# Expert stage: residual in token order, selection matrix stationary, last norm row by row

**Trace summary.** One profiled execution on the slowest core, in us unless ns is written; L12 is line 12 of the kernel. 1 busy time (PEld: TensorE's weight loads), 2 busy tenths in 40 slices (PEclk: granted clock), 3 DMA queues, 4 the chain that ended last, 5 costly groups with the idle time before them and its releaser, 6 DMA issues. The chain is left out here.

```text
span 3610.6 us, 38410 instructions
## 1 busy us (share of the span) xinstructions
PE 3367.5 (93%) x14592; PEld 2308.6 (64%) x14592; DVE 1615.0 (45%) x2304; ACT 662.6 (18%) x1059; POOL 310.8 (9%) x240
## 2 busy tenths in 40 slices
PE   6999987899998999987899997998969998899998
PEld 5888844588887888844488885745744443434342
DVE  4665365466646665356366635343335001311112
ACT  1111015111102111015111103323542000100001
POOL 2110000111100111000111101001220000000000
PEclk8999998999999999998999998899989999899999
DMA  5443221343323433221244321222112233799995
GB/s 131 116 114 93 76 57 30 82 116 90 102 94 82 107 97 99 78 59 35 82 103 101 105 88 30 83 71 63 42 47 76 70 99 123 305 409 410 410 409 238
DMA packets 490115, 453.19 MB, mean 126 GB/s; under 512 B 33995, under 2 KB 438782, under 8 KB 489757
## 3 DMA queue, kind: packets, MB, share of 16 engines
q1 hardware_dynamic: 487920, 449.97, 39.2%
q10 hardware_dynamic: 1452, 1.67, 0.4%
q0 software_dynamic: 640, 0.15, 0.0%
HBM read 445.96 MB, written 5.77 MB: 125 GB/s over the span
## 5 line engine op out<-in xcount | busy, mean ns | idle before, releaser
L457 PE MATMUL psum<-arena 128*128 128x256 f32 x7392 | 1622.2, 381 | 20.3 <-DVE arena L806 20.3
L457 PEld LDWEIGHTS psum<-arena 128*128 128x128 f32 x7392 | 1403.5, 190 | 221.5 <-issue 23.1
L871 DVE TENSOR_TENSOR arena<-arena 128x512 f32<-128x512 f32 (+2 forms) x152 | 96.8, 637 | 607.7 <-PE psum L457 577.9
L2149 PE MATMUL psum<-arena 128*64 128x512 f32 x1536 | 344.2, 598 | 0.8 <-ACT arena L2258 0.8
L354 POOL TENSOR_TENSOR arena<-arena 128x1024 f32<-128x1024 f32 x96 | 180.7, 1904 | 1044.4 <-DVE arena L861 999.3
L695 ACT COPY arena<-psum 128x256 f32<-128x256 f32 x104 | 38.9, 374 | 1182.1 <-PE psum L457 1182.1
L2149 PEld LDWEIGHTS psum<-arena 128*64 128x64 f32 x1536 | 106.8, 136 | 230.9 <-issue 229.9
L1386 PE MATMUL psum<-arena 128*128 128x512 f32 (+1 forms) x576 | 216.8, 537 | 12.6 <-ACT arena L1602 6.5
L1578 PE MATMUL psum<-arena 128*128 128x512 f32 x512 | 220.3, 591 | 0.0
L567 PE MATMUL psum<-arena 128*128 128x512 f32 x416 | 187.4, 608 | 9.8 <-DVE arena L1013 6.2
L2365 DVE SCALAR_TENSOR_TENSOR arena<-psum,arena 128x512 f32<-128x512 f32 x64 | 48.1, 751 | 330.3 <-PE psum L2159 330.0
(11 more groups left out here) (394 smaller groups left out, 2907.1 us busy)
## 6 DMA issues: line engine op xcount, KB each, us to landing
arena<-in_w_gate_dram SPq DMA_DIRECT2D x64, 1024.0 KB, 14.3
arena<-in_w_up_dram SPq DMA_DIRECT2D x64, 1024.0 KB, 14.8
arena<-in_w_down_dram SPq DMA_DIRECT2D x64, 1024.0 KB, 17.2
arena<-in_ffn_w_gate_dram SPq DMA_DIRECT2D x88, 512.0 KB, 5.6
arena<-in_ffn_w_up_dram SPq DMA_DIRECT2D x88, 512.0 KB, 7.1
arena<-in_ffn_w_down_dram SPq DMA_DIRECT2D x96, 384.0 KB, 3.8
arena<-in_w_in_dram SPq DMA_DIRECT2D x144, 256.0 KB, 3.1
arena<-in_ada_w_dram SPq DMA_DIRECT2D x48, 512.0 KB, 4.0
```

Source lines behind the costliest of these rows:

```text
L457: mm = pe.matmul(psum[:, b0 + b, c:c + HT], w, right(x), start=(first and c == 0), stop=last, skip_group_check=True)
L871: dve.tensor_tensor(sv[:, 0, :, :], a21, a22, ALU.add)
L2149: mm = pe.matmul(psum[64 * e:64 * e + 64, bank0 + half, :], x[:, k, 64 * e:64 * e + 64], ring[u % SLOTS][:, e, half * 512:(half + 1) * 512 ...
```

**Timings so far.**

| what | before |
|---|---|
| median of 3 runs | 3611.2 us (3610.89 to 3615.24) |
| the profiled execution: its own time, its span | 3612.3 us, 3610.6 us |
| TensorE matmul busy | 3367.5 us (93%) |
| VectorE / ScalarE / GpSimd busy | 1615.0 / 662.6 / 310.8 us |
| preparation of the expert stage, 3067 to 3091 us: TensorE busy, granted clock | 9.05 us of 24, 0.61 |
| pairs, 3160 to 3500 us: TensorE busy, granted clock, DMA | 335.27 us of 340, 1.00, 410 GB/s |
| tail, 3584 to 3611 us: TensorE / VectorE / ScalarE busy | 19.38 / 11.55 / 7.43 us of 27 |

**Reference program.**

```python
def rmsnorm(x, w):
    xf = x.astype(jnp.float32)
    y = xf * lax.rsqrt(jnp.mean(xf * xf, axis=-1, keepdims=True) + EPS)
    return (y * w.astype(jnp.float32)).astype(x.dtype)
...
def expert_choice_ffn(xn, router_w, w_gate, w_up, w_down):
    b, n, d = xn.shape
    cap = CAPACITY_FACTOR * n // N_EXPERTS
    logits = jnp.einsum('bnd,de->ben', xn, router_w).astype(jnp.float32)
    aff = jax.nn.softmax(logits, axis=1)
    gate, idx = lax.top_k(aff, cap)
    xg = jax.vmap(lambda xs, ix: xs[ix])(xn, idx)
    hid = jax.nn.silu(jnp.einsum('becd,edf->becf', xg, w_gate)) * jnp.einsum('becd,edf->becf', xg, w_up)
    y = jnp.einsum('becf,efd->becd', hid, w_down) * gate[..., None].astype(xn.dtype)
    scatter = lambda ix, ys: jnp.zeros((n, d), ys.dtype).at[ix.reshape(-1)].add(ys.reshape(-1, d))
    return jax.vmap(scatter)(idx, y)
...
        xf_l = rmsnorm(h, norm2_w[layer]) * (1 + sc2_l) + sh2_l
        h = h + g2_l * expert_choice_ffn(xf_l, *moe_args)
...
    return rmsnorm(h, final_norm_w)
```

**Change tried.** In the preparation the residual is transposed into token order too (8 more rounds of 4 transposes, each round copied by ScalarE, into the memory of `xf`), and the modulation gate is spread into rows (2 rounds more). In each pair `y` is weighed by the routing gate and by the gate row in one VectorE operation instead of a ScalarE one; each put-back matmul has 128 columns of `scatter` stationary and 512 columns of `y` moving; VectorE adds the result to the token-ordered residual without a product. At the end each block of 128 tokens gets its sum of squares on ScalarE (Square with an accumulated sum), a square root, a reciprocal and one output product of 1024 columns. The squares by matmul, the transposes to token order and the feature-ordered norm at the end are gone. A square root on a dummy operand stands before the first block.

```diff
--- before.py
+++ after.py
@@ -2007,9 +2007,6 @@
                 return v.rearrange("p (a b c) -> p a b c", b=shape[1], c=shape[2])
             return v

-        OUT_BANKS = (5, 6, 7, 0, 1, 2, 3, 5)
-
-
         res = place(KT, T)
         ident = place(128)
         mod = place(49, 2)[:, 1:, :]
@@ -2019,6 +2016,7 @@
         rstd = place(T)
         xf = place(KT, T)
         xf_tok = place(NT, D)
+        res_tok = xf.rearrange("p a b -> p (a b)").rearrange("p (t n) -> p t n", n=D)
         one_hot = place(NT, E * CAP)
         squares = one_hot.rearrange("p a b -> p (a b)").rearrange("p (a b) -> p a b", b=T)
         scatter = place(T)
@@ -2030,7 +2028,8 @@
         w_router = place(KT, E)
         w_scaled = place(KT, E)
         shift_part = place(1)
-        std_row = place(T)[0:1]
+        gate_row = place(D)
+        f_sq = place(NT)
         aff = place(NT, E)
         amax, asum = place(NT), place(NT)
         slot_tok = place(NT, E)
...
@@ -2076,7 +2075,7 @@
                     sp.dma_start(ring[u % SLOTS], src.rearrange("e p c -> p e c"))\
                       .then_inc(w_ready[u % SLOTS], 16)
             for t in range(NT):
-                sp.wait_ge(s["out_ok"], 2 * t + 2)
+                sp.wait_ge(s["out_ok"], t + 1)
                 sp.dma_start(d["out"][0, t * 128:(t + 1) * 128, :], out_tok[:, t, :]).then_inc(s["out_done"], 16)
             sp.wait_ge(s["out_done"], 16 * NT)

@@ -2127,6 +2126,17 @@
                     mm = pe.transpose(psum[:, 6 + r % 2, k * 128:(k + 1) * 128],
                                       xf[:, 4 * (r % 2) + k, (r // 2) * 128:(r // 2 + 1) * 128], ident)
                 mm.then_inc(s["tok_tr"], 1)
+            for r in range(2 * NT, 4 * NT + 2):
+                pe.wait_ge(s["tok_ok"], r - 1)
+                for k in range(4):
+                    out = psum[:, 6 + r % 2, k * 128:(k + 1) * 128]
+                    if r < 4 * NT:
+                        t = r // 2 - NT
+                        mm = pe.transpose(out, res[:, 4 * (r % 2) + k, t * 128:(t + 1) * 128], ident)
+                    else:
+                        col = mod[:, 40 + 4 * (r % 2) + k, 0:1]
+                        mm = pe.matmul(out, col.to_broadcast([128, 128]), ident, start=True, stop=True)
+                mm.then_inc(s["tok_tr"], 1)
             pe.wait_ge(s["slot_ok"], 1)
             for t in range(NT):
                 mm = pe.transpose(psum[:, 1, t * E:(t + 1) * E], slot_rows[:, t * 128:(t + 1) * 128],
@@ -2156,7 +2166,9 @@
                 if m == 0:
                     pe.wait_ge(s["y_free"], q + 2)
                     pe.wait_ge(s["scat_ok"], q + 1)
-                pe.matmul(psum[:, bank, :], y[:, m * 128:(m + 1) * 128], scatter, start=True, stop=True)\
+                t, half = m // 2, m % 2
+                pe.matmul(psum[:, bank, :], scatter[:, t * 128:(t + 1) * 128],
+                          y[:, half * 512:(half + 1) * 512], start=True, stop=True)\
                   .then_inc(s["sc_done"], 1)

             def pair(q, first, more):
@@ -2195,42 +2207,16 @@
                     both_experts(6, hidT, u, k, k == 0, k == KT - 1)

             pe.wait_ge(s["hot_ok"], 1)
-            pe.wait_ge(s["tok_ok"], 2 * NT)
+            pe.wait_ge(s["tok_ok"], 4 * NT + 2)
             gather(0)
             pair(0, 1, 1)
             with pe.Fori(0, PAIRS - 2) as i:
                 pair(i + 1, 0, 1)
             pair(PAIRS - 1, 0, 0)
-            def last_squares(k):
-                pe.wait_ge(s["fsq_ready"], k + 1)
-                pe.matmul(psum[0:1, 4, :], onesD[:, 0:1], xf[:, k, :], start=(k == 0), stop=(k == KT - 1))\
-                  .then_inc(s["fvar_done"], 1)
-
-            for m in range(KT):
+            for m in range(2 * NT):
                 if m >= 4:
                     pe.wait_ge(s["res_ok"], KT * (PAIRS - 1) + m - 3)
                 put_back(PAIRS - 1, m, m % 4)
-                if m >= 3:
-                    last_squares(m - 3)
-            for k in range(KT - 3, KT):
-                last_squares(k)
-
-            def to_tokens(r, b):
-                for k in range(4):
-                    mm = pe.transpose(psum[:, b, k * 128:(k + 1) * 128],
-                                      res[:, 4 * (r % 2) + k, (r // 2) * 128:(r // 2 + 1) * 128], ident)
-                mm.then_inc(s["out_tr"], 1)
-
-            for r, b in enumerate(OUT_BANKS):
-                if r == 7:
-                    pe.wait_ge(s["out_ok"], 1)
-                to_tokens(r, b)
-                if r == 1:
-
-                    pe.wait_ge(s["fstd"], 1)
-                    for t in range(NT):
-                        mm = pe.transpose(psum[:, 4, t:t + 1], std_row[:, t * 128:(t + 1) * 128], ident[0:1, 0:1])
-                    mm.then_inc(s["fstd_tr"], 1)

         @block.scalar
         def _(act):
@@ -2250,6 +2236,10 @@
                 act.wait_ge(s["tok_tr"], r + 1)
                 act.copy(xf_tok[:, r // 2, (r % 2) * 512:(r % 2 + 1) * 512], psum[:, 6 + r % 2, :])\
                    .then_inc(s["tok_ok"], 1)
+            for r in range(2 * NT, 4 * NT + 2):
+                act.wait_ge(s["tok_tr"], r + 1)
+                to = res_tok[:, r // 2 - NT, :] if r < 4 * NT else gate_row
+                act.copy(to[:, (r % 2) * 512:(r % 2 + 1) * 512], psum[:, 6 + r % 2, :]).then_inc(s["tok_ok"], 1)

             def halves(v):
                 return v.rearrange("p k c -> p (k c)")
@@ -2270,21 +2260,21 @@
                     act.copy(halves(xg[:, 0:4, :]), psum[:, 4, :]).then_inc(s["xg_act"], 1)
                 act.wait_ge(s["hT_done"], q + 1)
                 act.copy(halves(hidT[:, 0:4, :]), psum[:, 0, :]).then_inc(s["hT_act"], 1)
-                act.wait_ge(s["unit_used"], q * 24 + (SLOTS + 3 * KT))
-                act.wait_ge(s["scat_ok"], q + 1)
-                act.activation(y, psum[:, 6:8, :].rearrange("p b c -> p (b c)"), ACT.Copy,
-                               scale=gate).then_inc(s["y_free"], 1)

             act.wait_ge(s["const_in"], 64)
             pair(0, 1, 1)
             with act.Fori(0, PAIRS - 2) as i:
                 pair(i + 1, 0, 1)
             pair(PAIRS - 1, 0, 0)
-            for k in range(KT):
-                act.wait_ge(s["res_ok"], KT * (PAIRS - 1) + k + 1)
-                act.activation(xf[:, k, :], res[:, k, :], ACT.Square).then_inc(s["fsq_ready"], 1)
-            act.wait_ge(s["fvar_done"], KT)
-            act.activation(std_row, psum[0:1, 4, :], ACT.Sqrt, bias=eps6[0:1]).then_inc(s["fstd"], 1)
+            act.wait_ge(s["f_one"], 1)
+            act.activation(f_sq, f_rstd, ACT.Sqrt)
+            act.drain()
+            for t in range(NT):
+                act.wait_ge(s["res_ok"], KT * (PAIRS - 1) + 2 * t + 2)
+                act.activation(xf_tok[:, t, :], res_tok[:, t, :], ACT.Square, accum_out=f_sq[:, t:t + 1])
+                act.drain()
+                act.activation(f_rstd[:, t:t + 1], f_sq[:, t:t + 1], ACT.Sqrt, scale=1.0 / D, bias=eps6)\
+                   .then_inc(s["fstd"], 1)

         @block.vector
         def _(dve):
@@ -2362,12 +2352,18 @@
             def add_back(q, m, bank):
                 dve.wait_ge(s["sc_done"], q * 8 + (m + 1))

-                dve.scalar_tensor_tensor(out=res[:, m, :], in0=psum[:, bank, :], scalar=mod[:, 40 + m, 0:1],
-                                         in1=res[:, m, :], op0=ALU.mult, op1=ALU.add)\
-                   .then_inc(s["res_ok"], 1)
+                part = res_tok[:, m // 2, (m % 2) * 512:(m % 2 + 1) * 512]
+                dve.tensor_tensor(part, part, psum[:, bank, :], ALU.add).then_inc(s["res_ok"], 1)
+
+            def weigh(q):
+
+                dve.wait_ge(s["unit_used"], q * 24 + (SLOTS + 3 * KT))
+                dve.scalar_tensor_tensor(out=y, in0=psum[:, 6:8, :].rearrange("p b c -> p (b c)"), scalar=gate,
+                                         in1=gate_row, op0=ALU.mult, op1=ALU.mult).then_inc(s["y_free"], 1)

             def pair(q, first, more):
                 if not first:
+                    weigh(q - 1)
                     for m in range(KT):
                         add_back(q - 1, m, 4 + m % 2)
                 dve.wait_ge(s["silu_ok"], q + 1)
@@ -2386,21 +2382,25 @@
                 dve.drain()
                 dve.sem_inc(s["scat_ok"], 1)

+            def finish(t):
+                dve.wait_ge(s["fstd"], t + 1)
+                dve.reciprocal(f_rstd[:, t:t + 1], f_rstd[:, t:t + 1])
+                dve.drain()
+                dve.scalar_tensor_tensor(out=out_tok[:, t, :], in0=res_tok[:, t, :], scalar=f_rstd[:, t:t + 1],
+                                         in1=final_w, op0=ALU.mult, op1=ALU.mult).then_inc(s["out_ok"], 1)
+
+            dve.memset(f_rstd, 1.0).then_inc(s["f_one"], 1)
             pair(0, 1, 1)
             with dve.Fori(0, PAIRS - 2) as i:
                 pair(i + 1, 0, 1)
             pair(PAIRS - 1, 0, 0)
-            for m in range(KT):
-                add_back(PAIRS - 1, m, m % 4)
-            dve.wait_ge(s["fstd_tr"], 1)
```

(19 more changed lines are left out.)

**Estimate beforehand.** TensorE was taken to set the pace up to the last pair, VectorE in the tail after the change. Pairs 0.5 + tail 9.3 - rounds 0.5 + clock 1.2 = 10.5 us less, 3600.7 us, range 3596.0 to 3604.5 us.

**Effect.** Run time stayed within half a per cent, down by 0.3%.

In eight runs of each kernel the kernel after took 3600.73 us as its median (3596.73 to 3601.47), the kernel before 3611.01 us (3609.49 to 3615.24): 10.28 us less, a ratio of 0.997 with a 95% interval of 0.996 to 0.998. The profiled execution of the kernel after took 3597.85 us with a span of 3596.1 us, the second shortest of its eight.

A forecast was written before the change was run, and what follows sets the result against it.

The forecast's parts named there:

- the tail behind the last pair: After the last pair: VectorE sets the pace and the tail takes 14.1 us, a gain of 9.3 us.
- the gain from the clock: First gather: TensorE no longer idle ahead of it, so the clock may stay up; 1.2 us counted of at most 2.6.
- the cost of the added rounds: Preparation: ten more rounds of transposes and copies reach about 3090 us, past the slot transposes' start; 0.5 us charged.
- the first put-back result: Start of the tail: 0.65 us from the weighing on VectorE until the first put-back arrives.
- the last block's square and root: Tail: VectorE's waits for ScalarE's square and root at the first and last block, 0.6 us together.
- the four output passes with their reciprocals: Tail: four passes of 1024 columns at 1.2 us, with reciprocal and drain at 0.3 us, 6.0 us.
- The pairs: Exposed last add-back ahead of the gather loses its product: some 0.07 us off 0.75, 0.5 us over seven pairs.
- The way to end slower that had been named: Added rounds two or three times slower, VectorE weighing delaying each pair's first put-back 1 to 2 us: 3616 us; slower 0.02.

**Why the prediction was right.**

**The outcome and its cause.** The kernel was forecast at 3600.7 us and measured at 3600.73 us, against 3611.01 us before. By the two traces the main cause is the tail behind the last pair: from the end of the last down matmul to the end of the last output product it took 23.46 us before and 14.15 us after, 9.31 us less. The median fell by 10.28 us. The terms were not as near as their sum: the gain from the clock and the cost of the added rounds were off by 1.6 and 0.5 us, a loss of 1.65 us in the last pair was not foreseen, and within the tail errors of about 1 us cancelled. That the total came so close is luck.

**The tail changed the engine that bounds it.** Before, TensorE ran for 16.6 us without a gap: 7.9 us of put-backs, with 7.3 us of squares between and behind them, then 1.4 us of transposes; after a short reciprocal VectorE's output products took 5.4 us more. After, the sum of squares is made on ScalarE from rows (1.06 us for a block of 128 tokens, beside VectorE's work), the residual needs no transposes, and the output product of a block starts while later blocks are still being added, since a block is complete after two of the eight put-backs. TensorE was busy for 19.38 us of 23.46 us before and for 7.14 us of 14.15 us after, VectorE for 11.55 us and 11.94 us. The granted clock was 1.00 for all of TensorE's work in both tails. The forecast was 14.1 us, with VectorE setting the pace. Its parts moved against each other: the first put-back result came 1.2 us after the weighing and not 0.65 us, and the next three adds waited 0.17 us each for TensorE; in return VectorE stood still for only some 0.15 us at the last block's square and root, and not at all at the first, where 0.6 us had been charged for the two. What is left of the 14.15 us makes some 5.5 us for the four output passes with their reciprocals, where 6.0 us had been counted: a pass took 1.28 us and not 1.2, a reciprocal 0.157 us with a short gap behind it and not 0.3. How the 9.3 us divide among the squares that left TensorE, the transposes that went and the earlier start of the output products is not shown, as no kernel with only one of them was run. The chain of before has 7.3 us of squares and 1.4 us of transposes; each is an upper bound for what taking that work alone off TensorE would have given, since what lies behind would have moved up only as far as the other engines allow.

**The first gather ran at full clock.** This was the step that missed in size: 1.2 us had been counted, out of at most 2.6 us, and the gather fell from 10.02 us to 7.43 us, the full 2.6 us. The slot transposes ahead of it fell too, from 0.62 to 0.43 us, so with the clock up 2.8 us came back in all. Before, the clock had risen to 0.97 from 3079 to 3082 us, in the last of the old transposes; TensorE was then idle from 3081.1 to 3088.8 us, and the granted clock of 3083 to 3096 us was 0.50, the lower level of 1.2 GHz, and 0.98 thereafter. After, the clock rose in the same transposes; TensorE was busy for 6.72 of the 7 us ahead of the slot transposes with the added rounds, and the clock was 1.00, the level of 2.4 GHz, from 3078 us through the whole gather. So it stayed up, as the forecast had supposed, where it had fallen before. The Trainium skill says in "TensorE: Matmul & The Clock Gate", Part 1, "What's actually happening", that "the default state is throttled, and activity releases the throttle"; the two traces agree, with 0.50 behind the idle stretch and 1.00 behind the busy one. It is one trace of each kernel, and no kernel with this activity alone was run. The added rounds as the cause are therefore argued from the two traces, and how often the gather runs fast is open.

**The added rounds cost nothing.** 0.5 us had been charged for their holding up the slot transposes, worked out from 0.8 us a round. That is the mean of the eight old rounds, most of which ran at a granted clock of 0.50, until 3079 us; the last two of them had copies at 0.70 us a round. Eight of the added ones took 0.66 us each and the other two 1.0 us each. TensorE was through with them 0.21 us before VectorE had finished ranking and released the slot transposes, so an eleventh would have cost time. From the stage's first load to the slot transposes 42.58 us passed, against 42.56 us before. The 0.17 us by which the stretch up to the first gather is shorter come from the slot transposes at full clock.

**The pairs hardly moved, as forecast.** The period of a pair went from 62.06 us to 62.00 us (five periods from the third gather to the eighth: 310.31 and 309.99 us). The exposed add ahead of the gather fell from 0.76 us to 0.70 us in the chain of waits, which is the whole of it. The weighing that moved to VectorE took 1.28 us, against 1.1 us on ScalarE, and was hidden behind the two weight units that stand ahead of the first put-back. A pass of the put-back matmul took 645 ns in the pairs with either operand stationary. The forecast was 0.5 us in all; 0.06 us times seven is 0.4 us. The way to end slower that had been named, weighing on VectorE holding up every pair by 1 to 2 us, did not happen.

**A term that nobody had: the last down matmuls.** The 64 passes of the last pair's down projection took 15.24 us before and 16.77 us after, at a granted clock of 0.73 from 3568 to 3573 us before and 0.50 from 3562 to 3567 us after. The low clock lasted from about 3567 to 3571 us before and from about 3560 to 3567 us after. In both kernels the fall comes some 2.5 us behind the end of a break of about 1.9 us, in which TensorE waits for VectorE's last add and the product with the up projection, and where the other pairs have a gather. Between the break and the fall TensorE was at work. At full clock 16 such passes take 3.59 us, so 64 take 14.4 us: on these passes the fall cost 0.9 us in one trace and 2.4 us in the other, and the two passes ahead of them took 1.19 and 1.36 us. TensorE's work in this stretch is the same in both, and the breaks differ by 0.06 us, so whether the added 1.65 us belong to the change or to how long the low clock happened to last can't be told from one trace of each. That the break brings the fall about isn't shown either.

**The sum against the median.** Within the stage the traces give 10.84 us less, of which 12.49 us are gained (9.31 + 2.59 + 0.37 + 0.17 + 0.05) and 1.65 us lost behind the eighth gather. The forecast, 10.5 us, had the clock's gain short by 1.6 us (2.8 against 1.2), the rounds' cost too high by 0.5 us, and no loss in the last pair; 1.6 + 0.5 - 1.65 makes some 0.4 us, which is why the total fits. Ahead of the stage the profiled execution of after was 3.66 us shorter in code that is the same in both, 3.4 us of it by the first 630 us. I take this for spread between executions, since the medians differ by no more than the stage does: eight runs of the kernel before spread over 5.75 us, eight of the kernel after over 4.74 us.

**What to carry to other kernels.**

Behind the last heavy stage every engine's work is exposed, so add up what each engine has to do there: this tail fell from 23.5 to 14.2 us when 8.7 us of squares and transposes left the engine that also had the put-backs, although VectorE and ScalarE got wider operations for it. Work that a layout needs is cheapest in a stretch where its engine waits anyway; here ten rounds of transposes fitted beneath a serial search on VectorE with 0.21 us to spare and cost nothing. Compare the first matmul group behind such a wait with a later one of the same shape: 10.02 us against 7.41 us told of a low clock that activity in the wait may avoid.

**What the runs showed of the hardware.**

- Behind 7.7 us without a matmul the granted clock was 0.50 in the first 5 us of the first gather, and it was 1.00 when transposes filled that stretch: 10.02 us against 7.43 us for the same 64 passes. With the idle stretch it had been 0.97 from 3079 to 3082 us, averaged 0.79 in the microsecond behind that, and was 0.50 from 3083 us; the last matmul had ended at 3081.1 us.
- It also fell in the last pair of both kernels, some 2.5 us behind the end of a break of only 1.9 us: it was 0.73 from 3568 to 3573 us before and 0.50 from 3562 to 3567 us after, with TensorE busy throughout. The other pairs, whose gather starts within 1 us of the last put-back, showed 1.00.
- A VectorE scalar_tensor_tensor over 1024 columns took 1284 ns both with an input from PSUM and with all of them from SBUF, and 751 ns over 512 from PSUM: one wide operation is 0.22 us shorter than two halves.
